# Scatter of the expert outputs in plain float32 on row strips of 32

## The diff under test

`yh` and `yl` become one buffer `y` in plain float32; ScalarE copies its first half (512 columns) out of PSUM, VectorE the second, each waiting for its own half only. `selT` is plain float32. A turn of strips has four products, where it had eight. The turn's first half waits for both copies. The last scatter of a layer is done as two turns of strips, where it was eight whole products, and waits for both copies ahead of its first product.

```diff
         xh = [over(f"xh{t}", [P, KD, P], F32R, slot2 + (1 + t) * 4 * D) for t in range(NT)]
         xl = [over(f"xl{t}", [P, KD, P], F32R, (slot2 + 12 * D, slot1)[t]) for t in range(NT)]
         xg = [xT, over("xg1", [P, KD, 4 * CAP], F32, slot1 + 4 * D)]
-        yl = over("yl", [P, D], F32R, slot1 + 12 * D)
-        yh = over("yh", [P, D], F32R, home["p_sb"])
+        y = over("y", [P, D], F32, home["p_sb"])
         sel = over("sel", [P, NT, 4 * CAP], F32R, home["mix"])
-        selT = over("selT", [P, 2, T], F32R, home["mix"] + 2048)
+        selT = over("selT", [P, 2, T], F32, home["mix"] + 2048)
         selg = mflat[:, 1024:1280].rearrange("p (t c) -> p t c", t=NT)
         sil = mflat[:, 1280:1536]
         h_sb = mflat[:, 1536:1792]
...
 
         L = [dict((n, sem(f"{n}_{l}")) for n in (
             "gu_in0", "gu_in1", "gu_in2", "gu_in3", "gu_in4", "dn_in0", "dn_in1", "dn_in2", "dn_in3", "dn_in4", "sel_ready", "selg_ready", "xg_full", "xg_even", "xg_odd", "sel0_full", "sel0_copied",
-            "ht_full", "ht_copied", "gu_full", "silu_done", "h_ready", "y_full", "y_part", "y_split", "selT_ready", "window_done", "rank_moved", "strips_done"))
+            "ht_full", "ht_copied", "gu_full", "silu_done", "h_ready", "y_full", "y_even", "y_odd", "selT_ready", "window_done", "rank_moved", "strips_done"))
              for l in range(2)]
 
         def value(stage):
...
                                          wd(s)[:, j, n * 512:(n + 1) * 512], start=(j == 0), stop=(j == 1))
                         ins.then_inc(S["y_full"], 1)
 
-                def scatter(at, buf):
-
-                    pe.wait_ge(S["selT_ready"], at + 1)
-                    for n in range(2):
-                        pe.wait_ge(S["y_split"], at * 2 + (n + 1))
+                def scatter(turn, at, buf):
+
+                    if turn == 0:
+                        pe.wait_ge(S["selT_ready"], at + 1)
+                        pe.wait_ge(S["y_even"], at + 1)
+                        pe.wait_ge(S["y_odd"], at + 1)
+                    else:
+                        pe.wait_ge(S["strips_done"], at + 1)
+                    for b in range(2):
+                        n = (turn + b) % 2
                         for t in range(NT):
-                            for part in (yh, yl):
-                                ins = mm(bank[4 + 2 * t + n][:, :], selT[:, buf, t * P:(t + 1) * P],
-                                         part[:, n * 512:(n + 1) * 512], start=False, stop=False, skip_group_check=True)
-                    return ins
-
-                def scatter_strips(turn, buf):
-
-                    for part in (yh, yl):
-                        for b in range(2):
-                            n = (turn + b) % 2
-                            for t in range(NT):
-                                seats = slice(b * CAP + t * SEATS, b * CAP + (t + 1) * SEATS)
-                                ins = mm(bank[4 + 2 * t + n][:, :], selT[seats, buf, t * P:(t + 1) * P],
-                                   part[seats, n * 512:(n + 1) * 512], start=False, stop=False, skip_group_check=True)
+                            seats = slice(b * CAP + t * SEATS, b * CAP + (t + 1) * SEATS)
+                            ins = mm(bank[4 + 2 * t + n][:, :], selT[seats, buf, t * P:(t + 1) * P],
+                                     y[seats, n * 512:(n + 1) * 512], start=False, stop=False, skip_group_check=True)
+                    if turn == 0:
+                        ins.then_inc(S["strips_done"], 1)
                     return ins
 
                 def start(w):
...
                     if not (first and j == 0):
                         gate_up(quad, slots, buf, half)
                     if not (first and j == 0):
-
-                        pe.wait_ge(S["selT_ready"], at)
-                        pe.wait_ge(S["y_split"], at * 2)
-                        scatter_strips(0, 1 - half).then_inc(S["strips_done"], 1)
+                        scatter(0, at - 1, 1 - half)
                     if ahead:
                         gather_ahead(quad + 1, 2 * half)
                         if not (first and j == 0):
-                            pe.wait_ge(S["strips_done"], w * (PAIRS - 1) + (o * 4 + j))
-                            scatter_strips(1, 1 - half)
+                            scatter(1, at - 1, 1 - half)
                         ins = turn_h(at)
                     else:
                         ins = turn_h(at)
-                        pe.wait_ge(S["strips_done"], w * (PAIRS - 1) + (o * 4 + j))
-                        scatter_strips(1, 1 - half)
+                        scatter(1, at - 1, 1 - half)
                     if not (last and j == 3):
                         pe.wait_ge(S["selg_ready"], at + 2)
                         ins = turn_sel()
...
                             pair(w, o, j)
                     for j in range(4):
                         pair(w, 7, j, last=True)
-                    scatter(w * PAIRS + (PAIRS - 1), 1).then_inc(S["window_done"], 1)
+                    scatter(0, w * PAIRS + (PAIRS - 1), 1)
+                    scatter(1, w * PAIRS + (PAIRS - 1), 1).then_inc(S["window_done"], 1)
                     with pe.If(w + 1 < windows):
                         start(w + 1)
 
...
                         return act.activation(a, src, cp, accum_out=gate_of[:, 1 - j:2 - j])
                     return act.activation(a, src, cp)
 
-                def split_y(at):
-
-                    for n in range(2):
-                        act.wait_ge(S["y_full"], at * 2 + (3 + n))
-                        act.activation(yh[:, n * 512:(n + 1) * 512], s_bank[n][:, :], cp).then_inc(S["y_part"], 1)
+                def take_y(at):
+
+                    act.wait_ge(S["y_full"], at * 2 + 3)
+                    act.activation(y[:, 0:512], s_bank[0][:, :], cp).then_inc(S["y_even"], 1)
 
                 def pair(w, o, j, last=False):
                     at = w * PAIRS + o * 4 + j
...
                     if not (last and j == 3):
                         turned(half, 1)
                     turned(half, 0).then_inc(S["ht_copied"], 1)
-                    split_y(at)
+                    take_y(at)
 
                 with act.Fori(0, windows) as w:
                     take_xg(w * QUADS, 0, 0, bank[0])
...
                     dve.tensor_copy(xg[buf][:, 2 * piece:2 * piece + 2, :],
                                     src[:, :].rearrange("p (k c) -> p k c", k=2)).then_inc(S["xg_odd"], 1)
 
-                def split_y(at):
-                    for n in range(2):
-                        c = slice(n * 512, (n + 1) * 512)
-                        dve.wait_ge(S["y_part"], at * 2 + (n + 1))
-                        tt(yl[:, c], s_bank[n][:, :], yh[:, c].bitcast(F32), ALU.subtract).then_inc(S["y_split"], 1)
+                def take_y(at):
+                    dve.wait_ge(S["y_full"], at * 2 + 4)
+                    dve.tensor_copy(y[:, 512:1024], s_bank[1][:, :]).then_inc(S["y_odd"], 1)
 
                 def pair(w, o, j, last=False):
                     at = w * PAIRS + o * 4 + j
...
                         make_selT(1 - half)
                     else:
                         next_window(w)
-                    split_y(at)
+                    take_y(at)
 
                 def next_window(w):
 
```

## What the kernel has to compute

```python
def layer(x, ...):
    x = layer_norm(ALPHA * x + mixer(x))
    scores = sigmoid(x @ w_router)                 # pick experts of each token, weights w
    routed = 0
    for e in experts:                              # 64, rows = the tokens that chose e
        h = silu(x[rows_e] @ w_gate[e]) * (x[rows_e] @ w_up[e])       # 1024 -> 256
        routed[rows_e] += (h @ w_down[e]) * w[rows_e, e]              # 256 -> 1024
    return layer_norm(ALPHA * x + routed + shared(x))
```

## The kernel as it stood

| | |
|---|---|
| time, median of 3 | 1352.27 us (1351.65 to 1352.84) |
| the profiled execution's own time | 1354.85 us |
| its span | 1353.1 us |
| TensorE busy | 1287.9 us, 95% |
| VectorE, ScalarE busy | 406.0 us (30%), 285.8 us (21%) |
| L1056, strips with `yh`, 496 of them | 62.9 us busy, 496 ns each |
| L1056, strips with `yl`, 496 of them | 49.7 us busy, 388 ns each |
| L1794, VectorE `yl`, 128 of them | 88.5 us busy, 692 ns each |
| L1338, ScalarE `yh`, 128 of them | 76.4 us busy, 597 ns each |
| first strips of the first layer | start at 228.9 us |
| mean granted TensorE clock | 0.989 |

### One profiled run, no edit

How to read it: one execution, slowest core, us unless ns; L and a number is a source line. 1 busy time by engine, 2 the same in 40 slices (tenths; PEclk the granted TensorE clock), 3 DMA queues, 4 the chain that set the end, 5 groups by cost and what they waited for, 6 DMA issues and landing times.

```text
span 1353.1 us, 18346 instructions
## 1 busy us (share of the span) xinstructions
PE 1287.9 (95%) x7018; PEld 626.1 (46%) x7018; DVE 406.0 (30%) x876; ACT 285.8 (21%) x714; POOL 23.9 (2%) x37
## 2 busy tenths in 40 slices
PE   7987999999999999999979999999999999999995
PEld 3555574444444444444334557544444444444442
DVE  1566461222222222222241535322222222222214
ACT  0243321122122112211110333121221221122111
POOL 1100000000000000000001000000000000000000
PEclk9998999999999999999989999999999999999998
DMA  8830277899999999999974317579999999999993
GB/s 333 267 117 10 87 287 279 331 417 417 419 419 416 418 418 418 417 418 418 380 310 173 141 37 287 225 279 404 417 417 418 417 417 418 419 417 417 419 418 137
DMA packets 83899, 449.02 MB, mean 332 GB/s; under 512 B 7024, under 2 KB 7152, under 8 KB 50576
## 3 DMA queue, kind: packets, MB, share of 16 engines
q1 hardware_dynamic: 74976, 414.04, 75.4%
q0 software_dynamic: 8880, 34.38, 7.2%
HBM read 447.34 MB, written 1.05 MB: 331 GB/s over the span
## 4 chain that ended last, share of the span: by engine, by line
PE 42%; issue 38%; DMA 15%; DVE 3%; ACT 1%; SPq 1%; ACTq 0%; DVEq 0%; POOLq 0%
DMA ring<-in_l_exp_up_dram 13%; PE bank L1023 12%; PE bank L583 9%; PE bank L1034 4%; PE bank L902 4%; PE bank L985 2%; PE bank L1056 1%; DMA mring<-in_l_w_qkv_dram 1%; PE bank L607 1%; PE bank L633 1%; PE bank L594 1%; DMA mring<-in_l_w_in_dram 1%; SPq L361 1%; ACT ring L1178 1%; PE bank L922 1%
## 5 line engine op out<-in xcount | busy, mean ns | idle before, releaser
L1034 PE MATMUL bank<-ring,pt_sb 128*64 128x512 f32 x1008 | 233.8, 598 | 4.0 <-ACT pt_sb L1332 2.2
L1023 PE MATMUL bank<-ring,xT 128*64 128x512 f32 x992 | 226.0, 594 | 6.2 <-DMA ring<-in_l_exp_up_dram 4.4
L1023 PE MATMUL bank<-ring,xg 128*64 128x512 f32 x1024 | 226.1, 594 | 5.6 <-DMA ring<-in_l_exp_up_dram 5.6
L1779 DVE SCALAR_TENSOR_TENSOR mix<-bank,gate_of,mix 128x256 f32<-128x256 f32 x64 | 31.0, 484 | 400.5 <-ACT mix L1324 400.5
L1023 PEld LDWEIGHTS bank<-ring,xg 128*64 128x64 f32 x1024 | 76.6, 137 | 152.4 <-issue 142.9
L1023 PEld LDWEIGHTS bank<-ring,xT 128*64 128x64 f32 x992 | 76.5, 137 | 151.6 <-issue 142.9
L985 PE MATMUL bank<-sel,xh 128*128 128x256 f32 x512 | 139.6, 306 | 1.7 <-ACT xT L1319 0.6
L583 PE MATMUL bank<-mring,xT 128*128 128x512 f32 (+1 forms) x320 | 135.5, 581 | 4.4 <-DMA mring<-in_l_w_in_dram 1.9
L1794 DVE TENSOR_TENSOR yl<-bank,yh 128x512 fp32r<-128x512 f32 x128 | 88.5, 692 | 131.8 <-ACT yh L1338 131.8
L985 PE MATMUL bank<-sel,xl 128*128 128x256 f32 x512 | 127.0, 281 | 0.0
L1034 PEld LDWEIGHTS bank<-ring,pt_sb 128*64 128x64 f32 x1008 | 68.8, 136 | 123.8 <-issue 119.1
(11 more groups left out here) (224 smaller groups left out, 964.5 us busy)
## 6 DMA issues: line engine op xcount, KB each, us to landing
ring<-in_l_exp_gate_dram SPq DMA_DIRECT2D x126, 1024.0 KB, 14.2
ring<-in_l_exp_up_dram SPq DMA_DIRECT2D x126, 1024.0 KB, 17.3
ring<-in_l_exp_down_dram SPq DMA_DIRECT2D x126, 1024.0 KB, 17.6
mring<-in_l_w_qkv_dram POOLq DMA_DIRECT2D x5, 2048.0 KB, 8.8
mring<-in_l_w_out_dram POOLq DMA_DIRECT2D x4, 2048.0 KB, 8.4
mring<-in_l_w_in_dram POOLq DMA_DIRECT2D x3, 2048.0 KB, 15.4
ring<-in_l_sh_gate_dram SPq DMA_DIRECT2D x2, 1024.0 KB, 4.9
ring<-in_l_sh_up_dram SPq DMA_DIRECT2D x2, 1024.0 KB, 7.6
```

Source lines behind the costliest of these rows:

```text
L1023: ins = mm(bank[1][b * CAP:(b + 1) * CAP, :], xg[buf][:, k, c:c + CAP], wgu(s)[:, :, k, :], start=(k == 0), stop=(k == KD - 1))
L1034: ins = mm(s_bank[n][b * CAP:(b + 1) * CAP, :], comb[:, buf, j * P + b * CAP:j * P + (b + 1) * CAP], wd(s)[:, j, n * 512:(n + 1) * 512], s ...
L1779: stt(h_sb, bank[1][:, FF:2 * FF], gate_of[:, j:j + 1], sil, ALU.mult, ALU.mult).then_inc(S["h_ready"], 1)
```

## Expected

TensorE was to bound all 31 periods: per layer 31 x 0.7 = 21.7 us, less 8.5 us of slack, is 13 us, two layers 26 us, giving 1379 us, range 1363 to 1410.

## Timing with the edit

The edit cost 2.5% of the run time.

The changed kernel takes 1386.03 us (median of 4, 1385.39 to 1387.16), the kernel before 1351.96 us in the same measurement: 34 us more, a ratio of 1.0247 with a 95% interval of 1.0231 to 1.0262. The profiled execution took 1385.92 us, its span is 1384.0 us.

What follows compares the result with a forecast made beforehand.

Steps and rivals of the forecast that it cites:

- The limits: Expert stage, per layer: TensorE bounds about 14 of 31 periods at 14.6 us, the weight stream 17 at 15.1 us.
- Four strips side by side: Scatter turns: plain float32 strips run side by side as before; if records block the next strip, 2.1 us, over 1500 us.
- The size of a turn: Strips on TensorE: two steps, 0.86 us, plus 0.12 us to enter and fill: 0.98 us, 0.3 us more per turn.
- The upper case: Strips on TensorE: each step pays the fill, up to 0.85 us more per pair, a pair's period of 15.45 us.
- The slack is used up first: Periods at the DMA's pace: 17 x 0.5 = 8.5 us of slack per layer comes off TensorE's added time.
- The copies taken away give nothing: ScalarE loses one 0.60 us copy and VectorE the subtraction per pair; neither is waited for, so nothing is given back.
- The last scatter within 1 us: Layer's end: stays within 1 us, as half its products' wait for VectorE goes and the passes grow.
- The way to the other side: Float32 strips add only 0.25 us per pair or less, slack eats 17 of 31 periods: 1354 us or a little below.

## Afterwards

### Why the prediction was right, and which term was too small

The main cause of the 34 us is that a product in plain float32 streams its 512 columns four times (two records of 0.43 us), where the two float32r parts streamed them twice in all. A turn is two steps of four strips side by side; it went from 0.67 to 1.07 us on TensorE, and a pair of experts from 14.60 to 15.41 us. With `y` and `selT` in float32r and everything else as changed the kernel took 1350.31 us, against 1353.54 of the kernel before; with half the columns in the same plain float32 products it took 1352.34 us.

- **The limits.** The prediction said that TensorE bounds about 14 of a layer's 31 periods, one per pair of experts (14.6 us) and the weight stream 17 (15.1 us), with 0.5 us of slack in each of the latter. With half of each down matrix left out of the weight stream the kernel before fell by 15.5 us, where the slack came to 2 x 17 x 0.5 = 17. Right, within 1.5 us: TensorE waited for the stream in 31 pairs of the two layers, where the prediction had 34.
- **Four strips side by side.** The forecast hung on four plain float32 strips, two records each, running side by side; if one strip's second record had held up the next strip, a turn would have taken 2.1 us and the kernel over 1500. Right: eight records in 1.07 us.
- **The size of a turn.** Here the sum was too small. It took 0.98 us for a turn, two steps of 0.43 us and 0.12 us to enter and fill, 0.3 us more than before, and then counted 0.7 us per pair as a middle between 0.6 and 0.85. Measured are 1.07 us, 0.40 more per turn and 0.81 per pair: a turn pays 0.21 us beside its two steps and not 0.12. The old turn already showed it: 0.67 us less two float32r steps of 0.23 us leaves 0.21 us, all of which stays in the new turn. The upper case, that each step pays the 0.12 us, came near the number (15.45 us per pair, measured 15.41), but a turn of a single float32r step, with the low part left out, took 0.44 us and so paid the same 0.21 us for one step.
- **The sum with measured terms.** 62 pairs at 0.81 us are 50.2 us, the layers' ends add 1.3, four turns that fill an old wait for VectorE take off 1.6, and the slack takes off 15.5: 34.4 us, against 34.1 measured. The three times of the kernel before, 1351.96, 1353.54 and 1352.69 us, differ by 1.6 us, so no better agreement can be asked for. The forecast of 1379 us was 7 us short; the range of 1363 to 1410 held the time.
- **The slack is used up first.** The prediction took 8.5 us per layer off the loss, since TensorE had waited that long for the stream anyway. With the lighter stream the two kernels differ by 49.5 us instead of 34. Right: the difference is the 15.5 us of slack.
- **The copies taken away give nothing.** The prediction took the copies off ScalarE and VectorE to be hidden work. Right: with as much work put back on ScalarE and VectorE the period stayed 15.41 us and the kernel took 1388.03 us, 2 us over the changed kernel in another measurement (their ratios to the kernel before are 1.0255 and 1.0247, with intervals that overlap), of which 0.64 us per layer is the wait at its end.
- **The last scatter within 1 us.** The bound held, with 0.65 us more per layer by the two traces, but both reasons given were the wrong way round. The prediction had half of the products' wait for VectorE go: the wait grew, from 0.29 us ahead of the second half to 0.89 us ahead of the first product, which now needs both copies, and the first product starts 0.95 us later. And it had the added passes lengthen the scatter: on strips side by side it became 0.30 us shorter, from its first product to the norm.
- **The way to the other side**, under 0.25 us more per pair because the 0.33 us of a part was mostly loading: it fell. The columns are 0.21 to 0.23 of the 0.33 us, and their part of each step doubled, to 0.43 us.

### What to carry to other kernels

Count the passes, not the instructions: four products in place of eight took longer here, as each streams its columns four times. As whole products of 128 rows, two float32r parts (high and low) take 0.46 us and one plain float32 product 0.86; in a turn of strips it is 0.67 against 1.07. The split's extra copies on other engines are free as long as they end before TensorE comes to the product. Where two limits lie 0.5 us apart in a period of 15, price a change against both: here 50 us more of TensorE work cost 34, and taking 29 us off TensorE's busy time won 3. Before a new form is priced, take the old form's columns off its measured time: what is left, here 0.21 us per turn, is carried over whole.

### What the runs showed of the hardware

Four strips of 32 rows, with 512 columns, take 0.33 us per step in float32r and 0.53 us per step in plain float32 (half of a turn of two steps, 0.67 and 1.07 us), while whole products of 128 rows follow each other at 0.23 us in float32r in the kernel before:

```profile
679.48 0.39 PE L1045 MATMUL bank<-yl,selT 128*128 128x512 f32 x1
679.71 0.40 PE L1045 MATMUL bank<-yh,selT 128*128 128x512 f32 x1
679.94 0.40 PE L1045 MATMUL bank<-yl,selT 128*128 128x512 f32 x1
```

and at 0.43 us per record in plain float32, by the weight loads of the changed kernel with its last scatter done in whole products:

```profile
697.12 0.19 PEld L1060 LDWEIGHTS bank<-y,selT 128*128 128x128 f32 x1 [0.24 <-issue]
697.55 0.19 PEld L1060 LDWEIGHTS bank<-y,selT 128*128 128x128 f32 x1 [0.24 <-issue]
697.98 0.19 PEld L1060 LDWEIGHTS bank<-y,selT 128*128 128x128 f32 x1 [0.24 <-issue]
```

Against four products in turn, strips side by side thus gain 4 x 0.23 / 0.33 = 2.8 times in float32r and 4 x 0.43 / 0.53 = 3.2 times in plain float32; the 0.21 us that a turn pays once weigh less on the longer one. The Trainium skill, page "TensorE: Matmul & The Clock Gate", section "Measured speedup vs the span model", gives 3.07 times for four row tiles of 32 rows and 512 columns; the runs here lie on both sides of it. What the 0.21 us consist of was not tried.

A plain float32 product of 128 rows costs 2 x 0.43 = 0.86 us, 3.7 times the 0.23 us of a float32r one. The Trainium skill, page "FP8 and Floating Point Precision", section "TensorE Precision Notes", has true float32 as four passes through the array; the traces agree, and show them as two records of two passes (256 columns in one record took 0.21 us, where a float32r product of 512 takes 0.23).

That the two records of one strip do not hold up the next strip could not be read from the kernel before, which had plain float32 side by side only in two column groups. In the changed kernel the eight weight loads of a turn are all done within 0.31 us of its start:

```profile
687.23 0.31 PEld L1049 LDWEIGHTS bank<-y,selT 32*128 32x128 f32 x8 [0.81 <-issue]
687.24 1.14 PE L1049 MATMUL bank<-y,selT 32*128 32x512 f32 x8
```
